# Where the other tokens' state sums stand in the order of work of a linear-attention stage

**Profiler page.** The page is one execution under the profiler, slowest core; times in us unless marked ns, Lnnn a source line. Parts: engine busy times, 40 slices in busy tenths (PEclk is TensorE's granted clock), DMA queues, the critical chain, the costliest instruction groups (busy, mean ns, idle before and its releaser), DMA issues.

```text
span 300.1 us, 5035 instructions; the slowest of 8 cores (294.6 to 300.1 us)
## 1 busy us (share of the span) xinstructions
PE 220.9 (74%) x1621; PEld 113.6 (38%) x1621; DVE 169.0 (56%) x321; ACT 134.6 (45%) x225; POOL 84.6 (28%) x106
## 2 busy tenths in 40 slices
PE   0006105799989999999859997999898497798720
PEld 0003102375444544545424453445444244454300
DVE  0011407954484245649997677547866255756675
ACT  0054025633571364465723443627565218855304
POOL 8700000000000422335866256417451102511100
PEclk9999999799999999999997999999999779899965
DMA  6999999999980478411931776969539504203403
GB/s 145 214 163 161 213 236 160 154 248 186 220 118 0 49 93 87 91 37 35 158 53 38 84 197 93 197 93 199 89 50 147 85 8 163 113 3 110 173 0 140
DMA packets 28410, 36.04 MB, mean 120 GB/s; under 512 B 4893, under 2 KB 21472, under 8 KB 28384
## 3 DMA queue, kind: packets, MB, share of 16 engines
q0 software_dynamic: 20032, 17.33, 44.1%
q1 hardware_dynamic: 8352, 18.38, 21.4%
HBM read 47.26 MB, written 5.77 MB: 177 GB/s over the span
## 4 chain that ended last, share of the span: by engine, by line
PE 47%; DMA 26%; DVE 12%; issue 6%; ACT 5%; POOL 3%; DVEq 0%; ACTq 0%; SPq 0%; POOLq 0%
PE psb L534 45%; DMA arena<-wlr 16%; DMA arena<-wout 6%; DMA arena<-s 3%; DMA yp<-arena 2%; PE psb L773 1%; POOL arena L1299 1%; DVE arena L1228 1%; DVE arena L1149 1%; DVE arena L1261 1%; DVE arena L1001 1%; ACT arena L830 1%; ACT arena L972 1%; DVE arena L1281 1%; DVE arena L1266 1%
## 5 line engine op out<-in xcount | busy, mean ns | idle before, releaser
L534 PE MATMUL psb<-arena 128*128 128x512 bf16 (+7 forms) x1365 | 205.2, 306 | 68.0 <-ACT arena L814 22.2
L534 PEld LDWEIGHTS psb<-arena 128*128 128x128 bf16 (+2 forms) x1365 | 99.1, 100 | 167.4 <-issue 99.2
L957 ACT ACTIVATE arena<-psb 128x1024 bf16<-128x1024 f32 x32 | 32.5, 1033 | 24.9 <-PE psb L534 24.9
L1295 POOL DMA_DIRECT2D arena<-win x6 | 5.4, 910 | 89.1 <-PE psb L534 89.1
L1001 DVE TENSOR_TENSOR arena<-arena 128x512 f32<-128x512 f32 x24 | 14.7, 687 | 16.9 <-ACT arena L823 16.8
L773 PE MATMUL psb<-arena 128*128 128x129 bf16 x256 | 20.7, 226 | 3.5 <-ACT arena L957 3.0
L1344 POOL TENSOR_TENSOR arena<-arena 128x512 f32<-128x512 f32 x12 | 16.9, 1412 | 13.7 <-DVE arena L1123 13.7
L1328 POOL TENSOR_TENSOR arena<-arena 128x512 bf16<-128x512 f32 (+1 forms) x12 | 14.2, 1196 | 23.1 <-DVE arena L1109 23.1
L773 PEld LDWEIGHTS psb<-arena 128*128 128x128 bf16 x256 | 15.3, 100 | 10.4 <-issue 10.4
L995 DVE TENSOR_TENSOR arena<-arena 128x1024 bf16<-128x1024 f32 x3 | 3.7, 1218 | 26.2 <-DMA arena<-xT 26.2
L874 ACT CAST arena<-psb 128x512 bf16<-128x512 f32 x12 | 7.0, 586 | 21.1 <-PE psb L534 21.0
(11 more groups left out here) (108 smaller groups left out, 220.8 us busy)
## 6 DMA issues: line engine op xcount, KB each, us to landing
arena<-win POOLq DMA_DIRECT2D x7, 1024.0 KB, 46.1
arena<-xT SPq DMA_DIRECT2D x6, 1024.0 KB, 13.2
arena<-wmod POOLq DMA_DIRECT2D x6, 1024.0 KB, 21.2
arena<-xtm SPq DMA_DIRECT2D x6, 512.0 KB, 3.7
arena<-wout POOLq DMA_DIRECT2D x2, 1024.0 KB, 14.7
yp<-arena SPq DMA_DIRECT2D x4, 512.0 KB, 3.0
ndk<-arena SPq DMA_DIRECT2D x4, 256.0 KB, 3.0
ndv<-arena SPq DMA_DIRECT2D x4, 256.0 KB, 4.9
```

Of the source, the lines that this page charges most:

```text
L534: return nc.tensor.matmul(out, lhsT=lhsT, rhs=rhs, start=start, stop=stop)
L957: a.activation(out=E[n % 4], in_=psb2(it), func=AF.Exp, scale=SCALE_ATT).then_inc(EV[it][0], 1)
```

**Timings so far.**

- time, median of 3 runs: 302.09 us
- profiled execution: its own time: 301.23 us
- its span on the slowest core (the cores: 294.6 to 300.1 us): 300.1 us
- TensorE busy, share of the span: 220.9 us, 74%
- VectorE busy: 169.0 us, 56%
- ScalarE busy: 134.6 us, 45%
- GpSimd busy: 84.6 us, 28%
- the chain that ended last: TensorE, DMA, VectorE: 47%, 26%, 12%

**Reference program.**

```python
def step(s, inp):                       # one chunk; once forward, once on flipped tokens
    qc, kc, vc, gc = inp
    b = jnp.cumsum(gc, axis=1)
    o_inter = jnp.einsum('bchk,bhkv->bchv', qc * jnp.exp(b), s)
    att = jnp.einsum('bthk,btshk,bshk->bhts', qc, decay, kc)
    o_intra = jnp.einsum('bhts,bshv->bthv', att, vc)
    s_new = jnp.exp(b_last)[..., None] * s + jnp.einsum(
        'bshk,bshv->bhkv', kc * jnp.exp(b_last[:, None] - b), vc)
    return s_new, o_inter + o_intra
```

**Patch.** The item `oA` moves from the fourth place of the side list to the twelfth, behind the outputs of the first pair (`("go", 0)`). The seven items between move one place forward. No instruction is added, removed or resized.

```diff
-    side = [[it] for it in (("gc", 0), ("gd", 0), ("gc", 1), ("oA",), ("ga", 0), ("gA", 0), ("gc", 2), ("ga", 1), ("gc", 3), ("gd", 1), ("go", 0),
+    side = [[it] for it in (("gc", 0), ("gd", 0), ("gc", 1), ("ga", 0), ("gA", 0), ("gc", 2), ("ga", 1), ("gc", 3), ("gd", 1), ("go", 0), ("oA",),
                             ("ga", 2), ("gA", 1), ("hs", 0, 0), ("gc", 4), ("hs", 1, 0), ("ga", 3), ("hp", 0, 0), ("gc", 5), ("gd", 2), ("hp", 1, 0),
```

**Predicted.** TensorE was taken to set the stage's pace, broken by short waits for VectorE and GpSimd. Removing 2.8 us of waits less 1.5 us of longer key wait gains about 1.3 us: 302.1 to 300.8 us, range 298.4 to 303.2 us.

**Outcome.** The edit cost 1.2% of the run time.

The kernel after the change takes 305.52 us, the median of its runs, beside 301.69 us for the kernel before on the same chip. The ratio is 1.0122, with a 95% interval of 1.0077 to 1.0167: 1.2% slower. One of the four runs after the change, of 326.3 us, fell in a slow state of the chip; the median counts it (without it, it is 305.08 us), the ratio leaves it out. In the diff the sums stand in the eleventh place of the side list, not in the twelfth as the text above it says.

A forecast was written before the change was run, and what follows sets the result against it.

The forecast's parts named there:

- The two waits for VectorE (0.58 and 2.25 us): TensorE's waits for the sums' bank and the first tile's masked scores; both should go, gaining 2.8 us.
- The wait for the key: TensorE's wait for GpSimd's first scaled key; grows from 1.82 to about 3.3 us, as 24 matmuls (1.5 us) move later.
- The sums' VectorE work: Seven VectorE instructions near the third tile's scores; most should fit where VectorE idled 3.09 us.
- the way to the other side: TensorE waits for the sums' two banks, losing up to 3.8 us: about 304.6 us; slower by over 1% given 0.09.
- The shift: Behind the stage, output weights (TensorE waits 4.0 us for them) move forward with TensorE, so the gain passes on whole.

**Why the prediction was wrong.**

The kernel was forecast at 300.8 us, 1.3 us faster, with 298.4 to 303.2 us as the range; it became 1.2% slower, 305.52 us beside 301.69.

**The main cause.** The first tile's scores came too early in TensorE's order. The move pulled them not only ahead of the 24 matmuls of the other tokens' sums but ahead of a gate projection as well. GpSimd has the first tile's scaled key ready at 150.7 us before and 150.6 us after, so TensorE stood 4.43 us instead of 1.82, and ran at half clock behind it (the second part of the loss, a wait for banks, stands below). Moving only the seven other items forward made the kernel 1.0108 times as long, while moving only the sums gave 1.0023 (0.9988 to 1.0058). With the key made on GpSimd ahead of two gate multiplications (2.94 us) instead of behind them, the kernel after the change took 0.9927 of the kernel before, and the kernel before, with the same edit, 0.9991. So the key's lateness is what turns the change from a gain of 0.6% into a loss of 1.2%.

**The two waits for VectorE (0.58 and 2.25 us) should go.** Right: 0.23 and 0.17 us are left, so 2.4 us were gained there.

**The wait for the key should grow by the sums' 1.5 us to 3.3 us, as their matmuls no longer stand ahead of the first scores.** This is the step that failed. That the wait grows was right; what stands ahead of the first scores was read wrongly. The wait grew by 2.6 us, to 4.43, and this alone uses up the 2.4 us gained. The mixing of the two lists was overlooked: with one item less ahead of them, the first scores slip in front of the gate projection that had stood before them, and its eight matmuls no longer fill the wait. With only the sums moved, the wait for the key was 2.7 us, 0.9 us more than before; with only the other items moved, it was 3.64 us, 1.8 us more. So the sums' matmuls were worth 0.9 us and not 1.5, and the gate projection, put at nothing, 1.8 us. The 1.5 us does not follow from the row that it was taken from, either: 24 of 32 matmuls of 2.92 us are 2.2 us.

**The clock was left out of the sum.** After the change TensorE's granted clock fell to 0.50 (1.2 GHz) at the 4.43 us wait on all eight cores, and on five of them once more behind a wait of 2.16 us for the banks; before it, it fell once on each core. Busy time multiplied by the missing share of the clock, averaged over the cores, is 1.8 us before and 3.0 after. The waits were counted as if only their own length mattered. With the key early it is 1.3 us; two of the eight cores then keep the full clock. The Trainium skill, in "TensorE: Matmul & The Clock Gate", Part 1, says that the half rate is the default and that activity releases it. That the clock here is 0.50 right behind the pauses of 4.43 and 2.16 us agrees.

**The sums' VectorE work should fit into an idle stretch, with a wait for their banks as the way to the other side.** The named danger came in part. The idle stretch is still there (2.70 us), but ahead of the sums, whose matmuls VectorE awaits in it. Its 3.5 us of work on them begins at 165.91 us, and at 167.75 us TensorE wants their banks: they were dealt to the second pair's state sums, and TensorE waited 2.16 us for VectorE there. This was put at up to 3.8 us and counted as unlikely. With it the sum closes: on the slowest cores 2.6 us at the key, 2.2 at the banks and 1.1 of clock, less the 2.4 gained, make 3.5 us. The bank wait is not enough for the loss alone: the sums moved alone, with a bank wait of 2.8 us, took 1.0023 of the time before, and with six of VectorE's seven instructions on the sums left out of both kernels there is no bank wait, and the change still costs 302.49 - 299.72 = 2.8 us. No run took the bank wait away from the whole kernel by itself, so its share is not measured alone.

**The shift should pass on whole to the end.** Not quite, and with the other sign. The output weights are asked for 3.7 us later (219.13 and 222.84 us), but TensorE's wait for them falls from 4.0 to 3.1 us, and its last matmuls come 2.8 us later. That the spans differ by 3.8 us is in part luck: 1.0 us of it comes behind the last instruction of VectorE, where only stores are left.

What stays open is what the order of the change would take with other banks for the second pair, with the key late or early; this wasn't tried.

**What to carry to other kernels.**

When an item is taken out of an interleaved list, read the whole order anew on each engine: what moves up with it may reach a wait whose end is fixed by another engine, and then the work that used to cover that wait is paid in full behind it. A wait that looks small in the profile can be covered by just the work that is to be moved, so look up when its releaser is ready, and move the releaser (here one GpSimd instruction, which made the changed kernel 0.9927 of the kernel before instead of 1.0122) before the consumer. Count a pause of TensorE with the clock behind it (here 3.0 us instead of 1.8).

**What was not expected of the hardware.**

- A pause of the same length did not cost the same each time. In the kernel after, every core paused 2.16 or 2.17 us for the banks; behind it the granted clock fell to 0.50 on five cores and stayed at 1.00 on three. In the kernel before, it fell on two cores behind the 1.82 us wait for the key and on six behind the 2.26 us wait for the masked scores. With VectorE's work on the sums cut short, the same kernel paused 1.84 us for the key and kept the full clock on all eight cores.
- Taking a wait of 1.82 us from TensorE in the kernel before changed nothing that can be measured (0.9991, 0.9974 to 1.0007): the wait at the next VectorE result grew from 0.58 to 2.74 us.
